# V projection per token block inside the input norm's loop, with the weights as the moving operand (512 columns), and the norm's scaling in another order

### Which function is being tuned?

```python
def reference(x, ln_in_g, ln_in_b, w_in, ...):
    h = _layer_norm(x, ln_in_g, ln_in_b)      # mean and variance over the 1024 features
    ...
def _hybrid_layer(x, w_in, ...):
    h = x @ w_in                               # 1024 -> 9 parts of 1024
    q, k, v, z_sb, c_val, c_gate, z_cv, g_sb, g_cv = jnp.split(h, SPLIT_POINTS, axis=-1)
    o_sb = _stick_breaking_attention(to_heads(q), to_heads(k), to_heads(v))
    ...
```

### What does the change do?

Stages 1 and 2 become one loop. Per step, PE transposes block k, then does the V projection of block k-2. For that it uses `hT` of the block (128x128) as the stationary operand and the weights, in two halves `wv` of 1024x512, as the moving one: 16 matmuls with 512 columns per block, into four banks `po`. ACT alone copies V to SBUF, two copies with 512 columns per block. The two halves are loaded by POOL's queue at the start of the stage, and the first five loads of Q, K and Z weights are issued right behind them. The barrier between the stages, and the V weights' eight small loads, are gone. The weight loads are numbered anew (80 instead of 88 per sequence).

The norm is taken in another order: DVE writes (x - mean) * g_in as soon as the mean is there (one `scalar_tensor_tensor`), ACT then scales by the reciprocal deviation in place, POOL adds b_in. `nmr` is not computed in this stage any more. An x buffer is free again when DVE has read it.

```diff
 sp_prog:
                     if g >= NXT:
-                        e.wait_ge(s_t1, g - NXT + 1)
-                        e.wait_ge(s_mv, g - NXT + 1)
+                        e.wait_ge(s_mg, g - NXT + 1)
                     e.dma_start(out=xts[g % NXT], in_=x_d[s, tb * 128:(tb + 1) * 128, :]).then_inc(s_x[g % NXT], 16)
                 barrier(e, bk + 1)
-                barrier(e, bk + 2)
 pool_prog:
+                for i in range(2):
+                    e.dma_start(out=wv[i], in_=w_in[:, 2 * D + i * 512: 2 * D + (i + 1) * 512].rearrange("(k p) n -> p k n", p=128)).then_inc(s_wv[i], 16)
+                for i in range(NWS):
+                    w_load(e, w0 + i)
                 e.wait_ge(s_gb, 96 * s + 32)
                 for tb in range(NB):
                     g = s * NB + tb
-                    e.wait_ge(s_mg, g + 1)
+                    e.wait_ge(s_t1, g + 1)
                     if g >= NHB:
                         e.wait_ge(s_ltr, g - NHB + 1)
                     e.tensor_tensor(out=hbs[g % NHB], in0=t1s[g % NT1], in1=b_in, op=ALU.add).then_inc(s_hb, 1)
...
-                for i in range(NCH):
-                    w_load(e, w0 + i)
-                barrier(e, bk + 2)
-
-                for i in range(3 + NWS - 2):
-                    w_load(e, w0 + 8 + i)
-                nw = 3 + NWS - 2
+                nw = NWS
 pe_prog:
+                for k in range(NB + 2):
+                    if k < NB:
+                        g = s * NB + k
+                        b = k % 2
+                        e.wait_ge(s_hb, g + 1)
+                        if g >= 2:
+                            e.wait_ge(s_ht, g - 1)
+                        for fc in range(NCH):
+                            ins = e.matmul(out=lg[b][:, fc * 128:(fc + 1) * 128], lhsT=hbs[g % NHB][:, fc * 128:(fc + 1) * 128],
+                                           rhs=identb[:, :], start=True, stop=True)
+                        ins.then_inc(s_ltr, 1)
+                    if k >= 2:
+                        tb = k - 2
+                        e.wait_ge(s_ht, s * NB + tb + 1)
+                        for half in range(2):
+                            if tb == 0:
+                                e.wait_ge(s_wv[half], 16 * (s + 1))
+                            if tb >= 2:
+                                bank_wait(e, (s, "v", tb - 2, half))
+                            for kc in range(NCH):
+                                ins = e.matmul(out=po[(2 * tb + half) % 4][:, :], lhsT=hT3[:, kc, tb * 128:(tb + 1) * 128],
+                                               rhs=wv[half][:, kc, :], start=(kc == 0), stop=(kc == NCH - 1))
+                            ins.then_inc(s_acc, 1)
                 barrier(e, bk + 1)
-
-                for j, (c, g4) in enumerate(PAIRS):
-                    wt = w_wait(e, w0 + c)
-                    acc = PP[j % 6]
-                    if j >= 6:
-                        bank_wait(e, (s, "v") + PAIRS[j - 6])
-                    for j4 in range(4):
-                        tb_ = g4 * 4 + j4
-                        for kc in range(NCH):
-                            ins = e.matmul(out=acc[:, j4 * 128:(j4 + 1) * 128], lhsT=hT3[:, kc, tb_ * 128:(tb_ + 1) * 128],
-                                           rhs=wt[:, kc, :], start=(kc == 0), stop=(kc == NCH - 1))
-                    ins.then_inc(s_acc, 1)
-                barrier(e, bk + 2)
 act_prog:
-                for k in range(NB + 8):
-                    if 0 <= k - 2 < NB:
-                        g = s * NB + k - 2
+                for k in range(NB + 6):
+                    if 0 <= k - 1 < NB:
+                        g = s * NB + k - 1
                         e.wait_ge(s_mv, g + 1)
                         e.activation(out=rstd[g % NST][:, :], in_=mv[g % NST][:, 1:2], func=AF.Sqrt,
                                      bias=epsb[:, :], scale=1.0).then_inc(s_sqrt, 1)
+                    if 0 <= k - 2 < NB:
+                        g = s * NB + k - 2
+                        e.wait_ge(s_mg, g + 1)
+                        e.wait_ge(s_rcp, g + 1)
+                        e.activation(out=t1s[g % NT1], in_=t1s[g % NT1], func=AF.Identity,
+                                     scale=rstd[g % NST][:, :]).then_inc(s_t1, 1)
                     if 0 <= k - 4 < NB:
-                        g = s * NB + k - 4
-                        e.wait_ge(s_nmr, g + 1)
-                        if g >= NT1:
-                            e.wait_ge(s_hb, g - NT1 + 1)
-                        e.activation(out=t1s[g % NT1], in_=xts[g % NXT], func=AF.Identity, bias=nmr[g % NST][:, :],
-                                     scale=rstd[g % NST][:, :]).then_inc(s_t1, 1)
...
+                    if 0 <= k - 6 < NB:
+                        tb = k - 6
+                        for half in range(2):
+                            e.wait_ge(s_acc, ACC[s, "v", tb, half])
+                            e.activation(out=vrev3[:, tb, half * 512:(half + 1) * 512],
+                                         in_=po[(2 * tb + half) % 4][:, :], func=AF.Copy).then_inc(s_evA, 1)
 dve_prog:
...
-                        e.scalar_tensor_tensor(out=nmr[b][:, :], in0=mv[b][:, 0:1], scalar=-1.0,
-                                               in1=rstd[b][:, :], op0=ALU.mult, op1=ALU.mult).then_inc(s_nmr, 1)
-                    if 0 <= k - 5 < NB:
-                        g = s * NB + k - 5
-                        e.wait_ge(s_t1, g + 1)
-                        e.tensor_tensor(out=t1s[g % NT1], in0=t1s[g % NT1], in1=g_in, op=ALU.mult).then_inc(s_mg, 1)
+                    if k < NB:
+                        g = s * NB + k
+                        e.wait_ge(s_mv, g + 1)
+                        if g >= NT1:
+                            e.wait_ge(s_hb, g - NT1 + 1)
+                        e.scalar_tensor_tensor(out=t1s[g % NT1], in0=xts[g % NXT], scalar=mv[g % NST][:, 0:1], in1=g_in,
+                                               op0=ALU.subtract, op1=ALU.mult).then_inc(s_mg, 1)
```

More of the change, by code:

```diff
@@ L72, in tile_plan @@
     for s in range(NSEQ):
-        for c, g4 in PAIRS:
-            tiles.append(((s, "v", c, g4), "A" if (c + g4) % 2 == 0 else "D", c))
+        for tb in range(NB):
+            for half in range(2):
+                tiles.append(((s, "v", tb, half), "A", None))
         for gi, t4 in PROJ:
-            tiles.append(((s, "qkz"[gi], 0, t4), "AD"[gi > 0], 8 + gi))
+            tiles.append(((s, "qkz"[gi], 0, t4), "AD"[gi > 0], gi))
         for n in range(NI):
@@ L192, in build_program @@
         hbs = [uview(36864 + i * 2048, 1024, BF16) for i in range(NHB)]
+        wv = [uview(71680 + i * 8192, NCH * 512, BF16).rearrange("p (k n) -> p k n", k=NCH) for i in range(2)]
         g_in = uview(43008, 1024, F32)
@@ L241, in build_program @@
         s_rcp = sem("s_rcp")
-        s_nmr = sem("s_nmr")
+        s_wv = [sem("s_wv%d" % i) for i in range(2)]
         s_t1 = sem("s_t1")
@@ L446, in pool_prog @@
                                     in1=PiX[g % NPIX][:, 1:L + 1], op=ALU.subtract).then_inc(s_sub, 1)
+                barrier(e, bk + 2)
+                for i in range(16):
+                    w_load(e, w0 + 24 + i)
                 barrier(e, bk + 3)
-                for i in range(16):
-                    w_load(e, w0 + 32 + i)
-                barrier(e, bk + 4)
                 for i in range(2):
@@ L534, in pe_prog @@
             for s in range(NSEQ):
[L535 removed]
+                bk = 1 + 7 * s
                 w0 = W_SEQ * s
[L537 to L546 removed]
```

176 lines of the change are left out of this document (74 added, 102 removed).

### What did one profiled run look like?

One profiled execution on the slowest core, in us unless ns is written; L12 is line 12 of the kernel. 1 busy time (PEld: TensorE's weight loads), 2 busy tenths in 40 slices (PEclk: granted clock), 3 DMA queues, 4 the chain that ended last, 5 costly groups with the idle time before them and its releaser, 6 DMA issues.

```text
span 3236.3 us, 48203 instructions; the slowest of 8 cores (3209.6 to 3236.3 us)
## 1 busy us (share of the span) xinstructions
PE 2529.9 (78%) x15076; PEld 1284.3 (40%) x15272; DVE 2261.8 (70%) x1979; ACT 1134.0 (35%) x1613; POOL 1814.8 (56%) x1069
## 2 busy tenths in 40 slices
PE   4588888888988995794517888889889889958843
PEld 3554444444433442341207444444445334423421
DVE  4439999999931786524972599999999128764178
ACT  2324444444411233312342344444444113342132
POOL 1427777777731477442552477777777115773436
PEclk9988998888679997897857888888885899979976
DMA  3337777775543423435242577666766433244252
GB/s 93 53 40 114 114 116 118 114 112 105 105 63 34 75 59 72 88 36 137 77 163 28 74 112 116 111 107 109 118 107 110 49 35 74 59 89 71 32 154 98
DMA packets 797976, 286.43 MB, mean 89 GB/s; under 512 B 759300, under 2 KB 779780, under 8 KB 797734
## 3 DMA queue, kind: packets, MB, share of 16 engines
q1 hardware_dynamic: 610534, 233.00, 34.0%
q0 software_dynamic: 187200, 50.34, 16.0%
HBM read 157.43 MB, written 33.55 MB: 59 GB/s over the span
## 4 chain that ended last, share of the span: by engine, by line
PE 50%; DVE 15%; DMA 12%; issue 11%; POOL 5%; ACT 4%; SPq 2%; POOLq 1%; DVEq 0%; ACTq 0%
PE lg L514 16%; PE po L514 13%; DVE U L937 7%; PE po L617 4%; PE lg L602 4%; POOL U L445 4%; DMA v_phases<-U 3%; ACT U L755 3%; PE lg L557 3%; DMA U<-w_out 2%; DMA U<-U 2%; PE lg L658 2%; PE po L658 2%; PE lg L597 2%; PE lg L599 1%
## 5 line engine op out<-in xcount | busy, mean ns | idle before, releaser
L937 DVE TENSOR_TENSOR_SCAN U<-U,po 128x1536 f32<-128x1536 f32 (+15 forms) x512 | 1221.7, 2408 | 47.1 <-ACT U L755 47.0
L445 POOL TENSOR_TENSOR U<-U 128x1536 bf16<-128x1536 f32 (+15 forms) x512 | 1022.4, 2000 | 364.7 <-DVE U L937 331.6
L755 ACT ACTIVATE U<-lg 128x1024 f32<-128x1024 f32 (+7 forms) x768 | 568.4, 775 | 553.3 <-PE lg L602 384.7
L514 PE MATMUL lg<-hT,ws 128*128 128x512 bf16 x2148 | 523.5, 398 | 139.4 <-ACT sg L805 59.5
L514 PE MATMUL po<-hT,ws 128*128 128x512 bf16 x1798 | 507.4, 428 | 71.5 <-DVE U L909 53.1
L617 PE MATMUL po<-U,R 128*64 128x128 bf16 x4352 | 390.0, 242 | 29.3 <-DMA U<-U 29.1
L514 PEld LDWEIGHTS lg<-hT,ws 128*128 128x128 bf16 x2176 | 219.1, 102 | 425.5 <-issue 194.9
L617 PEld LDWEIGHTS po<-U,R 128*64 128x64 bf16 x4352 | 298.6, 122 | 198.0 <-issue 190.4
L602 PE MATMUL lg<-U 64*128 64x384 bf16 (+3 forms) x1248 | 350.7, 386 | 0.6
L514 PEld LDWEIGHTS po<-hT,ws 128*128 128x128 bf16 x1920 | 190.8, 106 | 306.9 <-issue 146.4
L331 POOL DMA_DIRECT2D ws<-w_in x144 | 129.2, 902 | 290.9 <-PE lg L514 117.8
(11 more groups left out here) (124 smaller groups left out, 2922.1 us busy)
## 6 DMA issues: line engine op xcount, KB each, us to landing
ws<-w_in POOLq DMA_DIRECT2D x144, 256.0 KB, 5.9
U<-x SPq DMA_DIRECT2D x64, 512.0 KB, 4.6
y<-R SPq DMA_DIRECT2D x32, 512.0 KB, 2.6
U<-U SPq DMA_TRANSPOSE x512, 3.5
u_phases<-U SPq DMA_DIRECT2D x16, 512.0 KB, 2.6
U<-u_phases SPq DMA_DIRECT2D x64, 128.0 KB
v_phases<-U SPq DMA_DIRECT2D x64, 128.0 KB
U<-v_phases SPq DMA_DIRECT2D x16, 512.0 KB, 3.7
```

The source lines that it names most:

```text
L445: e.tensor_tensor(out=wb[g % NWB][:, 0:L], in0=PiX[g % NPIX][:, 0:L], in1=PiX[g % NPIX][:, 1:L + 1], op=ALU.subtract).then_inc(s_sub, 1)
L514: ins = e.matmul(out=acc, lhsT=wt[:, kc, :], rhs=rhs3[:, kc, t4 * 512:(t4 + 1) * 512], start=(kc == 0), stop=(kc == NCH - 1))
L755: e.activation(out=PiX[g % NPIX][:, 1 + p_ * 1024: 1 + p_ * 1024 + m], in_=lg[nqk % 2][:, 0:m], func=AF.Sigmoid, scale=-0.125).then_inc(s_ ...
L937: e.tensor_tensor_scan(out=PiX[ib][:, 1:L + 1], data0=PiX[ib][:, 1:L + 1], data1=zb, initial=1.0, op0=ALU.mult, op1=ALU.max).then_inc(s_sc ...
```

### How long did it take before?

| | |
|---|---|
| median of 3 runs | 3244.15 us |
| span of the profiled execution, slowest core (6) | 3236.3 us |
| spans of all cores | 3209.6 to 3236.3 us |
| own time of the profiled execution | its span of 3236.3 us is 7.9 us below the median of the runs; what lies around the span is taken as these 7.9 us |
| PE busy | 2529.9 us (78%) |
| DVE busy | 2261.8 us (70%) |
| POOL busy | 1814.8 us (56%) |
| ACT busy | 1134.0 us (35%) |

### What did the forecast say?

Stage 1 leaves PE idle, stage 2 everything else; merged, 41 + 56.0 + 2.4 + 5.9 + 2 + 1.7 = 109.0 us against 153.3 and 147.9. With Q's 2.2 us per sequence, 87.6 us less: 3157 us, range 3133 to 3195.

### What happened to the run time?

Faster: a run takes 3.2% less time than it did.

The changed kernel takes 3138.53 us (median of 5 runs, 3130.31 to 3227.49) against 3244.15 us before. The ratio is 0.968 with a 95% interval of 0.9657 to 0.9703: 105 us less, 3.2%. Forecast were 3157 us and a range of 3133 to 3195. Some executions of every kernel here were disturbed and took longer; the ratios compare the others, so they and not the medians are what to go by.

The account below looks back on a forecast made before the run.

Parts of the forecast that it names:

- Width worth nothing: V projection: 256 matmuls with 512 columns cost PE the same 57.8 us as 1024 with 128; booked zero.
- V's weights as the new wait: Merged loop's start: second half lands 41 us after SP's first load; PE waits some 10 us behind the third transposition.
- weights in time: Rival, 10%: halves land before 30 us, V starts after transposition 2, stretch 100.8 us, 16 us less in all, 3140 us.
- The clock comes back: PE after waiting for V's weights: returning to full clock costs 2.4 us, as at the start of stage 2.
- The cost of a block: Merged loop on PE: 3.61 us of V plus 0.46 us of transposition, 4.07 us a block.
- Handing over 2 us, end 1.7 us: Merged loop: 2 us in all for handing over (bounds 0 and 7); last copy, barrier and start of Q 1.7 us.
- the ring of ACT's copies: Rival, 17%: ACT's V copies before scaling let only two blocks run, 5.2 us a block, 18 us more per sequence, 3193 us.
- the lower level: Rival, 5%: short waits in the loop keep PE at 1.2 GHz, a block costs 7.22 + 1.01 us, 3282 us.
- The pace of DVE and POOL: Norm in the new order: DVE and POOL still take turns, staying at 3.7 us a block (bounds 3.55 and 3.8).
- The new order is worth nothing in the loop: Loop's start: block 2's transposition can come up to 4 us sooner, worth nothing while V's weights are later.
- Q with a warm PE, 2.2 us per sequence: Start of Q projection: first 49 matmuls take 11.1 us instead of 13.27, at 226 ns each.
- The 7.9 us around the span: Whole execution: 7.9 us added around the forecast span of 3148.7 us to give 3156.6.

Follow-up runs that it names:

- the waits for weights alone: The kernel before, stages unmerged, V's first five loads behind POOL's additions of blocks 9 to 13, Q's, K's and Z's first loads in stage 2: 3221.14 us, ratio 0.9904.
- the narrow version: The changed kernel with the V weights moved in pieces of 128 columns, 1024 matmuls per sequence, same loads and loop: 3141.41 us, ratio 0.9683.
- the second profile of the changed kernel: The changed kernel itself run once more, nothing changed, beside three other versions on the same chip: ratio 0.9673 to the kernel before.

### Why was the prediction right, point by point?

**What bounds: right.** The gain is V moved under the norm. Merging alone gives 0.967, the waits for weights alone 21 us by the stretches, the norm's order alone 22 us.

**Width worth nothing: right.** 4 us by the rows of the narrow version.

**V's weights as the new wait: right in kind, over-sized.** I took 41 us after SP's first load; it was 38.0 us in the rows above, with landings of 24.9 to 36.5 us after issue on that core where I had taken 40. Between the halves PE waited 8.9 us; I had said some 10. Early weights give some 13 us in the first sequence: that is what the step cost. The rival "weights in time" booked 8 us for it, because it began V 31 us after SP's first load; with early weights V begins after 25 to 29 us, and the stretch is 90 us, not 100.8.

**The clock comes back: right.** 2.4 us forecast; from 1645.45 to 1657.48 it is 12.03 us for what takes 9.5 us later on, 2.5 us more.

**The cost of a block: a little over-sized.** 4.07 us forecast, 3.90 measured. The term that was off is 1.805 us for a half block, read from a row of 16 matmuls whose time includes the end of the last one; in a stream 16 matmuls take 3.45 us, not 3.61. Over 15.5 blocks that is 2.6 us. The transposition in a warm PE, 0.46 us forecast, takes 0.45.

**Handing over 2 us, end 1.7 us:** nothing and 1.1. PE found every input ready; the ring of ACT's copies didn't close, and PE did not fall to the lower level in the loop. Together with the block cost and the weights these terms make the second sequence of core 0 101.0 us instead of 109.0.

**The pace of DVE and POOL: wrong.** I held the new norm to 3.7 us a block, with 3.55, the bare sum, as the lower bound; it is 3.29. Two things were wrong with it. I kept the handing over between the two engines, which the new order removes. And I took the bare sum as a bound: with the operation that DVE now has the sum is 1.28 + 2.35 = 3.63 us, and the blocks come closer than that, since each engine begins before the other has ended. It did no harm to the time, since PE sets the pace at 3.90, but the prediction's "the pace stays" is refuted.

**The new order is worth nothing in the loop: right in the number, by luck in part.** With late weights 0.967 against 0.968, with early weights 10 us per sequence. The reason given was that V's weights are later anyway, by some 10 us, with the third transposition 30 us after SP's first load in the old order as before. In the merged loop the old order brings it after 34 to 37 us, and PE waits for it and not for the weights. The two are so close that nothing shows; there was no margin of 10 us.

**Small loads come in time, Q starts at once: right** (1.08 us). **Q with a warm PE, 2.2 us per sequence:** the matmuls are as fast as forecast, 223 ns each, but from the first Q matmul to stage 8 the first sequence is no shorter (1313.8 and 1314.1 us). So this gain is not shown. The second sequence's last part is 6.5 us shorter, and was 1434 to 1438 us in the merged kernels and 1440 to 1447 in the serial ones; cores differ by as much. What caused it is not known and was not tested.

**Not foreseen:** the granted clock of 0.81 on two cores in the first sequence, which cost these two 10 us. Core 0 is the slowest of this execution; without these 10 us it would be core 4, 3.8 us faster. In the second profile of the changed kernel it was the same two cores; in the other versions with V in the loop no core was below 0.92 from 90 to 135 us.

**The 7.9 us around the span: wrong.** The span of the execution profiled before was 3236.3 us, and I took its distance from the median of the runs for time around the span. But that is mostly a difference between two executions. In every execution whose cores are listed, the time is 1.5 to 2.1 us longer than the span of its slowest core: here 3138.53 and 3136.9. So 6.3 us of the forecast were not there.

In sum the time came out 18 us below the forecast. In the mean of the cores 102.8 us went, where 87.6 were forecast: 2.2 and 11.1 us more than booked in the two stretches, 1.9 more behind them. The slowest core gained 3.4 us less than the mean, and the 6.3 us around the span complete the 18. So the largest part is the second sequence, in which the weights came sooner than forecast and a block was cheaper, and a third is no property of the change at all.

### What carries over to other kernels?

When two stages leave each other's engines idle, merging them gives most of the shorter one's time (here 46 to 50 of 66 us); ask first what now stands in the in-order queue ahead of work that could go on, because there the next wait appears (here 9 us for the second half of the weights; computing that half three steps later filled most of it). A part that is worth something alone (the norm, 22 us) can be worth nothing in company and come back when the next wait is removed, so test parts both alone and together. When two limits end at nearly the same time (here the norm in the old order and V's weights, some 35 and 38 us after SP's first load), removing either one shows nothing, and only removing both does. And look in the trace for what ended the wait, also where the time came out as expected. Loads that are "only earlier" are not free: five small ones beside x held the second transposition up by 4 us in a program that frees its x buffers late.

### What did the runs show of the hardware that I had not expected?

A granted clock of 0.81 for 60 us on two cores while the other two of their die, in the same loop, had 0.99 or 1.00: 4.73 instead of 3.90 us a block.

DVE's operation with two inputs from SBUF and POOL's addition, 1.28 and 2.35 us, came around every 3.29 us, less than their sum of 3.63. The Trainium skill (SBUF — State Buffer, Who interferes with whom) says that a DVE instruction with two SBUF inputs contends with a GpSimd instruction that reads SBUF, and that the contention is an exclusive lock. The rows agree in kind, DVE's operation being stretched to 1.61 us, but the distance of the blocks is some 0.3 us shorter than two whole instructions.
